# Constant products in the norms' pauses, seven squares added on VectorE, the last tile evacuated first, modulation loads moved back in the queue

## The edit

In the queue of loads, a modulation tile is now issued two weight tiles later. A projection that VectorE evacuates does so for its last tile before it splits a weight tile, not after. The norms with six added squares add seven. A new function `keep_busy` multiplies constants (the identity and a table) into a bank that nobody reads: `busy=(bank, (a, b, c))` gives the bank and the number of such products before the sums (or, at half width, after each block of sums), before the spread and after it. The kernel's short description also speaks of paired heads; the diff has nothing of that.

```diff
--- before.py
+++ after.py
@@ -440,13 +440,16 @@
                     self.dve_tile(dve, t, p)
 
             def dve_tile(self, dve, t, p):
+                last = self.who == "dve" and self.parts == 1 and t == self.count - 1
+                if last:
+                    self.evacuate(dve, t)
                 if t < self.count and p == min(1, self.parts - 1) and self.n0 + t + AHEAD < N_TILES:
                     split_lo(dve, self.n0 + t + AHEAD)
                 if self.parts > 1:
                     t = t - 1 if p == 1 or t == self.count else -1
                 if t < 0:
                     return
-                if self.who == "dve":
+                if self.who == "dve" and not last:
                     self.evacuate(dve, t)
                 if self.dve_work:
                     self.dve_work(dve, t, t % RING, t // 2)
@@ -640,6 +643,11 @@
                         nc.vector.scalar_tensor_tensor(lo, self.t[:, j % 2, :], self.bias(j), hi.bitcast(F32), ALU.add, ALU.subtract).then_inc(self.split.sem, 1)
 
 
+        def keep_busy(pe, number, n, columns=S):
+
+            for _ in range(n):
+                nc.tensor.matmul(bank[number][:, 0:columns], ident, tab("cos64", n=columns), start=True, stop=True)
+
         stat_column = itertools.cycle((96, 104, 112, 120))
 
         class TokenNorm(Stage):
@@ -647,7 +655,9 @@
 
 
 
-            def __init__(self, src, n, gain, made, added=0, hi=None, lo=None, bias=None, out=None, add=None, func=None, centered=False, scratch_kb=16, banks=(4, 5), mod=None):
+            def __init__(self, src, n, gain, made, added=0, hi=None, lo=None, bias=None, out=None, add=None, func=None, centered=False, scratch_kb=16, banks=(4, 5), mod=None, busy=None):
+                self.busy = busy
+                self.busy_before = bank_read.get(busy[0]) if busy else None
                 self.src = src if callable(src) else lambda k: src[:, k, :]
                 self.n, self.gain, self.added, self.hi, self.lo, self.bias = n, gain, added, hi, lo, bias
                 self.out, self.addto, self.func, self.centered, self.mod = out, add, func, centered, mod
@@ -676,10 +686,14 @@
 
             def pe_step(self, pe, i):
                 n, m = self.n, self.added
+                busy, counts = self.busy or (None, (0, 0, 0))
                 if i == 0:
                     for mark in self.before:
                         free_bank(pe, mark)
+                if i == (n if self.centered else n - 1 if m else 0):
+                    free_bank(pe, self.busy_before)
                 if m and i == n - 1:
+                    keep_busy(pe, busy, counts[0])
                     pe.wait_ge(self.added_up.sem, self.added_up.at(m - 1))
                     self.sum_block(0, self.total, True).then_inc(self.summed.sem, 1)
                     for k in range(m, n):
@@ -691,12 +705,15 @@
                         self.sum_block(NT, self.src(i), i == 0)
                     pe.wait_ge(self.squared.sem, self.squared.at(i + 1))
                     self.sum_block(0, self.sq[:, i % 2, :], i == 0 and not self.centered).then_inc(self.summed.sem, 1)
+                    keep_busy(pe, busy, counts[0], S // 2)
                 elif i == n:
+                    keep_busy(pe, busy, counts[1])
                     pe.wait_ge(self.rooted.sem, self.rooted.at(6 if self.centered else 2))
                     for b, columns in zip(self.banks, (self.root, self.mean)):
                         for j in range(NT):
                             last = nc.tensor.matmul(bank[b][:, j * P:(j + 1) * P], columns[:, j:j + 1].to_broadcast([P, P]), ident, start=True, stop=True)
                     last.then_inc(self.spread.sem, 1)
+                    keep_busy(pe, busy, counts[2])
 
             def act_step(self, act, i):
                 n, m = self.n, self.added
@@ -1432,7 +1449,7 @@
             def add(eng, b, t, j, half, free):
                 nc.vector.tensor_tensor(Y(t), b[:], Y(t), ALU.add).then_inc(free.sem, 1)
             y2 = Project(8, 4, P, HH, HL, [], add, evac_engine="dve", chunks=mla_out.done)
-            post = TokenNorm(Y, C, lambda k: GAIN[:, 8 + k:9 + k], y2.free, added=6, out=lambda k: XT[:, k, :], add=lambda k: XT[:, k, :])
+            post = TokenNorm(Y, C, lambda k: GAIN[:, 8 + k:9 + k], y2.free, added=7, out=lambda k: XT[:, k, :], add=lambda k: XT[:, k, :], busy=(7, (2, 1, 3)))
             post_gain = gate_gain(0)
             pre, pre_gain = odd_norm(post.normed)
             weave((y2, 0, 1), (ModBias(16, 44), 1.1, 1), (post_gain, 1.2, 1), (pre_gain, 1.3, 1), (post, 1.2, 1, 0, C + 1),
@@ -1442,7 +1459,7 @@
         def odd_norm(made):
 
             gains = mod_gain(1)
-            return TokenNorm(XT, C, lambda k: GAIN[:, k:k + 1], made, hi=HH, lo=HL, bias=lambda k: MOD[:, 24 + k:25 + k], banks=(5,)), gains
+            return TokenNorm(XT, C, lambda k: GAIN[:, k:k + 1], made, hi=HH, lo=HL, bias=lambda k: MOD[:, 24 + k:25 + k], banks=(5,), busy=(7, (1, 1, 2))), gains
 
         class HeadNorm(Stage):
 
@@ -1598,9 +1615,9 @@
             oh = lambda k: HH[:, k, :] if k < 4 else FH[:, k - 4, :]
             ol = lambda k: HL[:, k, :] if k < 4 else FL[:, k - 4, :]
             yp = Project(8, C, P, oh, ol, [(hn.split, 4)], plain_evac(Y, 0), chunks=[None] * 4 + [after(fox_out.done, k) for k in range(4)], ada=ada_next(range(7)))
-            post = TokenNorm(Y, C, lambda k: GAIN[:, 8 + k:9 + k], yp.free, added=6, out=lambda k: XT[:, k, :], add=lambda k: XT[:, k, :])
+            post = TokenNorm(Y, C, lambda k: GAIN[:, 8 + k:9 + k], yp.free, added=7, out=lambda k: XT[:, k, :], add=lambda k: XT[:, k, :], busy=(7, (2, 1, 3)))
             post_gain = gate_gain(1)
-            pre, pre_gain = second_norm(0, 0, post.normed, banks=(5,))
+            pre, pre_gain = second_norm(0, 0, post.normed, banks=(5,), busy=(7, (1, 1, 2)))
             weave((yp, 0, 1), (ModBias(44, 48), 1.1, 1), (post_gain, 1.15, 1), (post, 1.2, 1, 0, 8), (ModBias(48, 81), 7.2, 1), (pre_gain, 7.3, 1), (post, 8.3, 1, C, C + 1),
                   (post, 10, 1, C + 1, 2 * C + 2), (pre, 10.5, 1, 0, C + 1))
             return pre
@@ -1658,10 +1675,10 @@
                 if g < 3:
                     run(p2)
             if l == 0:
-                norm, gains = second_norm(1, 0, p2.free, added=6)
+                norm, gains = second_norm(1, 0, p2.free, added=7, busy=(7, (2, 1, 2)))
                 weave((p2, 0, 1), (ModBias(96, N_ADA), 4.1, 1), (gains, 4.2, 1), (lower_bounds(), 4.3, 1), (norm, 1.2, 1, 0, 8), (norm, 8.3, 1, 8, 9))
             else:
-                norm = TokenNorm(XT, C, lambda k: vec("final", k), p2.free, added=6, out=lambda k: XT[:, k, :])
+                norm = TokenNorm(XT, C, lambda k: vec("final", k), p2.free, added=7, out=lambda k: XT[:, k, :], busy=(7, (2, 1, 0)))
                 weave((p2, 0, 1), (norm, 1.2, 1, 0, 8), (norm, 8.3, 1, 8, 9), (norm, 9, 1, 9, 18))
             return norm
 
@@ -1746,10 +1763,10 @@
                     nc.vector.tensor_tensor(u, u, SG[:, half % 2, :], ALU.mult).then_inc(glu.sem, 1)
             pc = Project(16, C, P, HH, HL, [], conv_evac, dve_work=conv_work, chunks=n1.split, outer=2)
             conv = DepthwiseConv(U, Y, view(56, (2, 15, P)), glu, [9] * 7 + [15])
-            ln = TokenNorm(Y, C, lambda k: vec("ln_g", k), conv.made, hi=HH, lo=HL, bias=lambda k: vec("ln_b", k), func=ACT.Silu, centered=True, scratch_kb=40, banks=(6, 7))
+            ln = TokenNorm(Y, C, lambda k: vec("ln_g", k), conv.made, hi=HH, lo=HL, bias=lambda k: vec("ln_b", k), func=ACT.Silu, centered=True, scratch_kb=40, banks=(6, 7), busy=(3, (0, 2, 3)))
             weave((n1, 0, 0.1, C + 1, 2 * C + 2), (Do(None, None, pad), 1.9, 1), (pc, 2, 1), (conv, 3.3, 1), (ln, 6.4, 2, 0, 8), (ln, 20.5, 1, 8, 9))
             pr = Project(8, C, P, HH, HL, [], residual(48 + 16), evac_engine="dve", chunks=ln.split, ada=ada_next(range(7)), outer=3)
-            n2, gains = second_norm(0, 1, pr.free, added=6)
+            n2, gains = second_norm(0, 1, pr.free, added=7, busy=(7, (4, 1, 2)))
             weave((ln, 0, 0.1, C + 1, 2 * C + 2), (pr, 2, 1), (n2, 3.2, 0.2, 0, 3), (n2, 4.2, 1, 3, 8), (ModBias(81, 88), 7.2, 1), (gains, 7.3, 1), (n2, 8.3, 1, 8, 9))
             return n2
 
@@ -2330,7 +2347,7 @@
                     for l in range(len(LEVELS)):
                         run(Slot(H, 2 * h + d, l, woven, out))
             run(HgrnEnd(H))
-            n2, gains = second_norm(1, 1, pr.free, added=6)
+            n2, gains = second_norm(1, 1, pr.free, added=7, busy=(7, (4, 1, 2)))
             weave((pr, 2, 1), (gains, 2.1, 1), (n2, 3.2, 0.2, 0, 2), (n2, 4.2, 1, 2, 8), (n2, 10.3, 1, 8, 9))
             return n2
 
@@ -2375,7 +2392,7 @@
             for n in range(N_TILES):
                 if n >= RAW_RING:
                     weight(n)
-                a = ada_behind.get(n - RING)
+                a = ada_behind.get(n - RING - 2)
                 if a == 47:
                     sp.wait_ge(ada_summed, 48)
```

## The program it belongs to

```python
y = xf * lax.rsqrt(jnp.mean(xf * xf, axis=-1, keepdims=True) + NORM_EPS) * g    # rmsnorm over the 1024 channels
h = rmsnorm(x, g_pre[layer]) * (1.0 + scale[:, None, :]) + shift[:, None, :]     # shift, scale, gate from cond @ w_ada
...
x = x + gate[:, None, :] * rmsnorm(y, g_post[layer])                             # first block, after each mixer
...
y = jax.nn.silu(layer_norm(y, ln_g, ln_b))                                       # second block, conv layer: mean removed as well
return y @ w_out
...
a = jax.nn.relu(h @ w1); return (a * a) @ w2                                     # second block, MLP with its own norm before it
```

## The kernel as it stood

| | value |
|---|---|
| time, median of 3 runs | 2268.79 us (2268.78 to 2270.31) |
| the profiled execution's own time | 2276.49 us |
| its span | 2274.7 us |
| TensorE busy | 2103.7 us (92%) |
| VectorE busy | 1484.2 us (65%) |
| ScalarE busy | 921.3 us (41%) |
| granted TensorE clock, mean | 0.949 |
| chain of waits, by engine | PE 70%, DVE 17%, ACT 5%, DMA 4%, issue 4% |
| line 673 (sums), share of the chain | 2% |
| line 698 (spread), share of the chain | 1% |
| TensorE waits for `w_lo` of line 315 | 0.8 us in all |
| evacuation into `xT` (line 1629) | 750 ns each |
| scale and add of `post` (lines 781, 783) | 0.75 and 0.69 us each |
| sums of `pre` after the even layer | 13.78 us, from 384.94 us on |

### Profiler output for the unedited kernel

The page is one execution under the profiler, slowest core; times in us unless marked ns, Lnnn a source line. Parts: engine busy times, 40 slices in busy tenths (PEclk is TensorE's granted clock), DMA queues, the critical chain, the costliest instruction groups (busy, mean ns, idle before and its releaser), DMA issues.

```text
span 2274.7 us, 26800 instructions
## 1 busy us (share of the span) xinstructions
PE 2103.7 (92%) x9974; PEld 1655.0 (73%) x9974; DVE 1484.2 (65%) x2635; ACT 921.3 (41%) x1737; POOL 15.1 (1%) x15
## 2 busy tenths in 40 slices
PE   4897899999898899988999999899999989999998
PEld 2665557776565776667788887788888767888886
DVE  6566675666356489966665565799999865333343
ACT  3334544344343343343232233566656644232331
POOL 1000000000000000000000000000000000000000
PEclk8998998899899799988999999999999999999999
DMA  7432222333223311123655553211111112332331
GB/s 311 167 102 84 73 70 65 113 130 129 78 72 111 111 56 50 34 75 120 218 179 176 194 177 101 66 47 47 56 56 49 55 46 73 96 94 93 101 93 56
DMA packets 65983, 228.75 MB, mean 101 GB/s; under 512 B 7104, under 2 KB 9280, under 8 KB 65728
## 3 DMA queue, kind: packets, MB, share of 16 engines
q1 hardware_dynamic: 65856, 227.05, 29.6%
HBM read 224.93 MB, written 2.10 MB: 100 GB/s over the span
## 4 chain that ended last, share of the span: by engine, by line
PE 70%; DVE 17%; ACT 5%; DMA 4%; issue 4%; SPq 0%; DVEq 0%; ACTq 0%
PE bank L377 18%; PE bank L379 18%; PE bank L378 18%; DVE arena L1720 5%; PE bank L1982 4%; DMA w_raw<-weights_dram 4%; PE bank L673 2%; DVE w_lo L315 2%; DVE ada_raw L510 2%; PE bank L1171 1%; ACT w_hi L306 1%; PE bank L1196 1%; PE bank L2019 1%; PE bank L698 1%; DVE arena L494 1%
## 5 line engine op out<-in xcount | busy, mean ns | idle before, releaser
L377 PE MATMUL bank<-h_hi,w_hi 128*128 128x512 f32 (+1 forms) x1616 | 673.7, 417 | 33.9 <-DVE h_lo L640 13.0
L379 PE MATMUL bank<-h_hi,w_lo 128*128 128x512 f32 (+1 forms) x1616 | 644.6, 399 | 0.0
L378 PE MATMUL bank<-h_lo,w_hi 128*128 128x512 f32 (+1 forms) x1616 | 643.7, 398 | 0.0
L306 ACT ACTIVATE w_hi<-w_raw 128x1024 fp32r<-128x1024 f32 (+3 forms) x293 | 291.6, 996 | 431.0 <-DMA w_raw<-weights_dram 259.5
L315 DVE TENSOR_TENSOR w_lo<-w_raw,w_hi 128x1024 fp32r<-128x1024 f32 (+3 forms) x290 | 333.8, 1151 | 191.3 <-ACT w_hi L306 190.9
L377 PEld LDWEIGHTS bank<-h_hi,w_hi 128*128 128x128 f32 (+1 forms) x1616 | 312.6, 193 | 105.4 <-issue 36.4
L379 PEld LDWEIGHTS bank<-h_hi,w_lo 128*128 128x128 f32 (+1 forms) x1616 | 311.2, 193 | 70.4
L378 PEld LDWEIGHTS bank<-h_lo,w_hi 128*128 128x128 f32 (+1 forms) x1616 | 312.8, 194 | 63.6 <-issue 4.4
L377 PE MATMUL bank<-a_hi_t,w_hi 128*128 128x512 f32 x512 | 203.1, 397 | 1.6 <-DVE a_lo_t L1648 1.6
L378 PE MATMUL bank<-a_lo_t,w_hi 128*128 128x512 f32 x512 | 202.9, 396 | 0.0
L379 PE MATMUL bank<-a_hi_t,w_lo 128*128 128x512 f32 x512 | 202.9, 396 | 0.0
(11 more groups left out here) (253 smaller groups left out, 2433.1 us busy)
## 6 DMA issues: line engine op xcount, KB each, us to landing
w_raw<-weights_dram SPq DMA_DIRECT2D x261, 512.0 KB, 4.3
ada_raw<-ada_dram SPq DMA_DIRECT2D x128, 512.0 KB, 3.6
arena<-ada_dram SPq DMA_DIRECT2D x8, 1024.0 KB, 15.7
w_raw<-weights_dram SPq DMA_DIRECT2D x16, 256.0 KB, 2.7
xT<-x_dram SPq DMA_DIRECT2D x1, 2048.0 KB, 14.4
out_dram<-xT SPq DMA_DIRECT2D x8, 256.0 KB, 2.1
tables<-tables_dram SPq DMA_DIRECT2D x1, 1536.0 KB, 19.8
w_raw<-weights_dram SPq DMA_DIRECT2D x8, 144.0 KB, 3.6
```

What stands on the lines that cost most here:

```text
L306: nc.scalar.activation(WH[:, slot, 0:w], RAW[:, raw, 0:w], ACT.Copy).then_inc(w_hi_ready, 1)
L377: nc.tensor.matmul(o, WH[:, slot, cols], self.hi(k), start=(k == 0), stop=False)
L378: nc.tensor.matmul(o, WH[:, slot, cols], self.lo(k), start=False, stop=False)
L379: last = nc.tensor.matmul(o, WL[:, slot, cols], self.hi(k), start=False, stop=(k == self.K - 1))
```

## Measured

Faster: a run takes 1.0% less time than it did.

| | before | changed |
|---|---|---|
| median | 2268.78 us (2266.86 to 2270.31) | 2245.2 us (2239.7 to 2249.17) |
| ratio | | 0.9895, 95% interval 0.9867 to 0.9923 |
| the profiled execution's own time | 2276.49 us | 2239.7 us |
| its span | 2274.7 us | 2237.9 us |
| granted clock, mean | 0.949 | 0.969 |

The kernel became 1.05% faster, 23.6 us.

A forecast was written before the change was run, and what follows sets the result against it. Around the norms, the norm's own latency and then TensorE at half clock bound the path. Gains with the clock held summed to 30 us; less a quarter, and nothing for the loads, 22 us less: 2247 us, range 2236 to 2265.

The forecast's parts named there:

- the rest: Norms with the clock held: 30 us in sum, a quarter taken off for places where it still falls, 22 us less likeliest.
- the later modulation loads: Load queue: given nothing, since TensorE waits only 0.8 us for the lower weight halves in all.
- The pairs of norms: Two double norms, clock held: each 1.7 (sums and spread), 4.5 (second norm), 2.6 us (next matmuls), about 8.5.
- the second norm: Second norm of each of the two pairs: 4.5 us gained if the constant products hold the clock.
- the step it worked out: Odd layer's norm: a step of sums takes 1.4 us, so the sums fall from 13.8 us to about 11.5.
- the prediction's own way to the other side: Pairs' second norms: fillers too sparse, steps 2.6 us instead of 1.7; about 2280 us. Slower by over 0.2%: chance 0.09.
- The other five norms: Conv's layer norm 2 us, norm after the conv 4.5, two around the hgrn stage 3 and 2.5, last 1.2.
- The price of a product: A 512-column f32 product costs 0.59 us plus a 0.24 us gap: 0.83 us at full clock, about 1.7 at half.
- The late split: Before four norms: the 1.22 us split now follows the last evacuation; with one more add, sums start 1.9 us later.
- the seventh add: In the norms: one more add of 0.68 us follows the late split; the sums are 1 us shorter.

## Looking back

### Why the prediction was right, though two of its terms were wrong

It said 2247 us (2236 to 2265), and 2245.2 us was measured. Most of the gain came from the modulation loads that are issued two weight tiles later: alone they gave 20.8 us, and everything else together 9.1 us. The prediction had 0 us for the loads and 22 us for the rest. So the mechanism was wrong for most of the gain, and the sum came out by luck: one term was some 21 us too small and the others 13 us too large, and the two measured parts together, 30 us, are more than the 23.6 us of the whole change.

**The main cause was given nothing.** The prediction took the later modulation loads for worthless, "since TensorE waits only 0.8 us for the lower weight halves in all". With those loads alone moved, the old kernel took 2250.5 us instead of 2271.3, a gain of 20.8 us; with everything but them, 2262.2 us. The step failed because it looked at the last link only. A weight tile passes from the load queue to ScalarE (upper half), VectorE (lower half) and TensorE; ScalarE, not TensorE, stood waiting for it, 259.5 us in 89 waits. What stood behind the split in ScalarE's and VectorE's order, the softmax work of the attention stages for one, then came late; how much of the 20.8 us went that way was not measured. The profile page of the kernel before did show the weight loads, in its chain of the work that ended last, and with the modulation loads alone moved they are gone from it (the second view):

```profile
PE bank L377 18%; PE bank L379 18%; PE bank L378 18%; DVE arena L1720 5%; PE bank L1982 4%; DMA w_raw<-weights_dram 4%; PE bank L673 2%; DVE w_lo L315 2%; DVE ada_raw L510 2%; PE bank L1171 1%; ACT w_hi L306 1%; PE bank L1196 1%; PE bank L2019 1%; PE bank L698 1%; DVE arena L494 1%
```

```profile
PE bank L377 20%; PE bank L379 20%; PE bank L378 20%; DVE arena L1720 5%; PE bank L1982 4%; PE bank L673 2%; PE bank L1171 1%; PE bank L1196 1%; DVE w_lo L315 1%; PE bank L1185 1%; DVE arena L494 1%; PE bank L698 1%; PE bank L2019 1%; ACT arena L1214 1%; DVE ada_raw L510 1%
```

The share is 3.7% to one more digit, some 84 us; taking it away gave 20.8 us, so other work took most of its place in the chain. The queue and the two splitting engines, before:

```profile
502.12 0.33 SPq L2356 DMA_DIRECT2D ada_raw<-ada_dram  x1
502.49 0.43 SPq L2349 DMA_DIRECT2D w_raw<-weights_dram  x1
...
506.97 1.06 ACT L306 ACTIVATE w_hi<-w_raw 128x1024 fp32r<-128x1024 f32 x1 [2.44 <-DMA w_raw<-weights_dram]
508.06 1.23 DVE L315 TENSOR_TENSOR w_lo<-w_raw,w_hi 128x1024 fp32r<-128x1024 f32 x1 [3.17 <-ACT w_hi L306]
509.20 1.22 DVE L510 CUSTOM_DVE_ANT_0 ada_raw<-ada_raw,cond 128x1024 f32<-128x1024 f32 x1
...
510.46 0.33 SPq L2356 DMA_DIRECT2D ada_raw<-ada_dram  x1
510.83 0.43 SPq L2349 DMA_DIRECT2D w_raw<-weights_dram  x1
```

This is a loop: a weight load is issued behind a modulation load, lands about 4.5 us later, is split by ScalarE and VectorE, VectorE then sums a modulation tile, and only that sum lets the next modulation load go, with the next weight load behind it. This turn takes 8.3 us, and from 502 to 538 us four turns take 8.2 to 10.5 us, with one weight load issued and not yet split, though the ring has three places. By the code, in projections that are cut into parts, the sum of a tile stands one split later in VectorE's order than in uncut ones, which closes the loop. The changed kernel in the same stage:

```profile
488.13 0.33 SPq L2373 DMA_DIRECT2D ada_raw<-ada_dram  x1
488.50 0.43 SPq L2366 DMA_DIRECT2D w_raw<-weights_dram  x1
490.44 1.04 ACT L306 ACTIVATE w_hi<-w_raw 128x1024 fp32r<-128x1024 f32 x1
491.52 1.22 DVE L315 TENSOR_TENSOR w_lo<-w_raw,w_hi 128x1024 fp32r<-128x1024 f32 x1 [0.62 <-ACT w_hi L306]
```

The two loads still go out 0.37 us apart, but ScalarE starts 1.94 us after the issue, on a tile that had landed earlier. So it was the queue's order and not the two loads' sharing of bandwidth: with the modulation loads moved by only one tile the weight loads took 4.3 us to land in the median, as before, and yet the gain was the same (2250.7 us, 18.3 us of ScalarE's waits left). The Trainium skill, DMA: Bandwidth & Descriptors, section Anatomy of one DMA — SWDGE (gpsimd) path, says that DMA engines do not wait on semaphores and that any such wait happens on the issuing sequencer before dispatch. The trace agrees: the 951.2 us of waits for line 510 stand at the queue's issuing instructions, with weight loads behind them. Their length is no measure of the loss, as 895.0 us of them are left when the loads are one tile later.

**The pairs of norms were worth nothing.** The prediction gave each of the two pairs of norms behind the first block's layers about 8.5 us, if constant products held the clock; 4.5 of that were for the second norm, though the step it worked out (13.8 us of sums down to 11.5) gives 2.3. In the traces the first pair gained 1.8 us and the second lost 2.4. The clock fell inside both all the same, for 14 and 21 us. A step of the second norm's sums (one block and one half-width product) cost 1.32 us at full clock, where 1.4 was forecast, but 2.55 us at half, against 1.72 without products. That was the prediction's own way to the other side (2.6 us a step), and in the second pair it came true for part of the steps. Without products in the pairs the kernel took 2234.6 us, a ratio of 0.9843 (0.9818 to 0.9868) against 0.9895 (0.9867 to 0.9923) with them: they did not help there, and may have done harm. The traces place only 1.2 us net of that in the pairs themselves; two other kernels with the products took 49.4 and 48.0 us in the second pair, where the changed kernel took 50.9, so the size of the harm is not shown.

**The other five norms were sized well in their sum.** Forecast 2, 4.5, 3, 2.5 and 1.2 us for the conv's layer norm, the norm after the conv, those before and behind the hgrn stage and the last, 13.2 us in all; measured between the two traces 2.5, 6.0, 1.0, 2.4 and 1.1, 13.0 us. Here the products did it: in the trace of the changed kernel without them these five took 17.1 us longer. The two pairs and the stages between them were 8.1 us shorter there, and by the ratios of the medians all products together gave only about 5 us, with overlapping intervals. The late split (the last tile evacuated before the weight tile is split) and the seventh add showed as a cost only where no product filled the pause: leaving the products out, the gaps at three of these norms were 1.0 to 1.9 us longer than with the later loads alone.

**The price of a product was right by luck.** The forecast added TensorE's 0.59 us to an idle time of 0.24 us and got 0.83 us. That idle time lies before the weight loads of the line it was read from, and none before its products. In the traces a float32 product of 512 columns is two instructions that start 0.43 us apart, 0.86 us a product; eight such instructions take 3.59 us, as seven starts of 0.43 and the last one's 0.59.

The Trainium skill, TensorE: Matmul & The Clock Gate, section Part 1: The HAM clock gate, says that the default state is throttled and that activity releases the throttle. The trace agrees that the clock rises again while TensorE works: it stood at 1.00 from 779.4 us on, behind the second pair's spread. But before that the profile shows TensorE busy for 17.1 of 17.1 us at 0.50, and in the first pair for 12.0 of 12.0 us at 0.93, so the busy share in a profile did not tell whether the products would hold the clock.

### What to carry to other kernels

Read waits along the whole chain that feeds the bounding engine: an engine that waits little for its input may be late because an engine ahead of it, in its fixed order, waits for a load. Look also for loads in the chain of the work that ended last. In a queue whose loads wait for buffers to come free, do not put a load whose buffer comes free late ahead of one that is needed soon; count how many loads can then be under way. Constant products in pauses paid here in the five single norms, where the clock was at 0.50 for 18 us with them and for 62 us before; in the two pairs the clock fell all the same, and a step with a product took 2.55 us instead of 1.32. So decide place by place, with several runs each, as effects of 5 us are within the spread here.

### What the runs showed of the hardware

TensorE ran at 0.50 for 17.1 us with no idle time in the profile (which models the ends of matmuls), in alternating one-column sums and half-width constant products, and stood at 1.00 again at 779.4 us, behind the spread's products and the start of full-width ones. The same stage between the pairs ran with 24 us at half clock in two kernels and with 38 us in two others, 332.3 to 333.2 us against 337.5 to 337.6. The changed kernel's four runs took 2240, 2241, 2249 and 2249 us, at a mean granted clock of 0.969, 0.969, 0.963 and 0.963. So the time at half clock differs between kernels and between executions of one kernel.
